# Stick-breaking attention beside a convolution: a scan with two factors per step, and a third PSUM bank for projection tiles

### What does this kernel compute?

```python
# SEQ = 2048, D_MODEL = 1024, 16 heads of 64, blocks of 128 queries
def _stick_breaking_attention(q, k, v):
    # A[t,s] = sigmoid(l_ts) * prod_{s<j<t} (1 - sigmoid(l_tj)),  s < t
    for start in range(0, seq, Q_BLOCK):
        logits = einsum('bqhd,bkhd->bhqk', qf[:, start:end], kf[:, :end])
        log_not_beta = where(mask, log_sigmoid(-logits), 0.0)
        later = cumsum(log_not_beta, axis=3, reverse=True) - log_not_beta
        weights = where(mask, exp(log_sigmoid(logits) + later), 0.0)
        outs.append(einsum('bhqk,bkhd->bqhd', weights, vf[:, :end]))

def _hybrid_layer(x, ...):
    h = x @ w_in                       # q, k, v, z_sb, c_val, c_gate, z_cv, g_sb, g_cv
    y_sb = (o_sb * silu(z_sb)) @ w_sb_proj
    u = silu(layer_norm(causal_conv(c_val * sigmoid(c_gate))))
    y_cv = (u * silu(z_cv)) @ w_cv_proj
    merged = sigmoid(g_sb) * y_sb + sigmoid(g_cv) * y_cv
    return layer_norm(ALPHA * x + merged @ w_out)
```

### Which lines change?

The scan takes two factors per step: with `mids` the elements 1, 3, 5, ... and `ends` the elements 2, 4, 6, ... of a row, it computes `state = mids * state * ends` in L/2 steps and writes the running product to the even places. A `tensor_tensor` of L/2 elements then multiplies the even places 0, 2, 4, ... with `mids` and writes the odd places. Both operands of the scan are now f32 in SBUF with a step of two elements, where the second was a zero in PSUM read with a step of zero; both operands of the product lie in SBUF too. GpSimd waits for the product (`s_mid`). PSUM bank `po[1]`, which held the zero, becomes the third bank of `pj`.

```diff
-        pj = [po[2][:, :], po[3][:, :]]
-        czero = po[1][:, 0:1]
+        pj = [po[2][:, :], po[3][:, :], po[1][:, :]]
...
-        s_cz = sem("s_cz")
+        s_mid = sem("s_mid")
...
# GpSimd
-                    e.wait_ge(s_pix0, g + 1)
                     for hh in range(2):
-                        e.wait_ge(s_scan, 2 * g + hh + 1)
+                        e.wait_ge(s_mid, 2 * g + hh + 1)
...
# TensorE
-                                    if len(done) >= 2:
-                                        bank_wait(e, done[-2])
-                                    pe_gemm(e, (s, kind, tc, t4), pj[len(done) % 2], wt, hT3, t4)
+                                    if len(done) >= 3:
+                                        bank_wait(e, done[-3])
+                                    pe_gemm(e, (s, kind, tc, t4), pj[len(done) % 3], wt, hT3, t4)
...
# ScalarE
-                                pacc = pj[nt % 2]
+                                pacc = pj[nt % 3]
...
# VectorE
-                e.memset(czero, 0.0).then_inc(s_cz, 1)
-                e.wait_ge(s_cz, s + 1)
                 for n in range(NSL):
                     g = s * NSL + n
                     L = slot_len(n)
-                    zb = bass.AP(tensor=czero.tensor, offset=czero.offset, ap=[list(czero.ap[0]), [0, L]])
                     e.wait_ge(s_sig, QK_END[g])
                     for hh in range(2):
-                        e.tensor_tensor_scan(out=PiX[n][:, hh, 1:L + 1], data0=PiX[n][:, hh, 1:L + 1], data1=zb,
-                                             initial=1.0, op0=ALU.mult, op1=ALU.max).then_inc(s_scan, 1)
+                        ends = free_ap(PiX[n][:, hh, :], 2, [[2, L // 2]])
+                        mids = free_ap(PiX[n][:, hh, :], 1, [[2, L // 2]])
+                        e.tensor_tensor_scan(out=ends, data0=mids, data1=ends,
+                                             initial=1.0, op0=ALU.mult, op1=ALU.mult).then_inc(s_scan, 1)
+                    e.wait_ge(s_pix0, g + 1)
+                    for hh in range(2):
+                        mids = free_ap(PiX[n][:, hh, :], 1, [[2, L // 2]])
+                        e.wait_ge(s_scan, 2 * g + hh + 1)
+                        e.tensor_tensor(out=mids, in0=free_ap(PiX[n][:, hh, :], 0, [[2, L // 2]]), in1=mids,
+                                        op=ALU.mult).then_inc(s_mid, 1)
```

### What does the profiler show before the change?

How to read it: one execution, slowest core, us unless ns; L and a number is a source line. 1 busy time by engine, 2 the same in 40 slices (tenths; PEclk the granted TensorE clock), 3 DMA queues, 4 the chain that set the end, 5 groups by cost and what they waited for, 6 DMA issues and landing times.

```text
span 2530.9 us, 40146 instructions; the slowest of 8 cores (2487.3 to 2530.9 us)
## 1 busy us (share of the span) xinstructions
PE 2019.2 (80%) x11912; PEld 932.6 (37%) x11912; DVE 1872.9 (74%) x1336; ACT 1210.5 (48%) x1719; POOL 1838.2 (73%) x1383
## 2 busy tenths in 40 slices
PE   5977777767776898889939777787677769979996
PEld 3433333333333343334414333333333334434442
DVE  4478889889888455548873888998788865545588
ACT  3655555645654233622236665666456632346122
POOL 3468888888788377747843788988798875766576
PEclk9988888888898899999969888998888889999998
DMA  8458897997799353575664679977896875535763
GB/s 169 68 90 146 146 142 132 145 157 122 130 152 169 59 105 78 97 208 153 171 186 72 104 139 161 157 133 130 148 149 119 155 139 91 93 69 106 213 194 118
DMA packets 762864, 336.27 MB, mean 133 GB/s; under 512 B 689409, under 2 KB 722177, under 8 KB 762656
## 3 DMA queue, kind: packets, MB, share of 16 engines
q1 hardware_dynamic: 606944, 249.76, 46.8%
q0 software_dynamic: 124800, 50.34, 17.8%
q10 hardware_dynamic: 30912, 33.61, 4.6%
HBM read 182.63 MB, written 58.72 MB: 95 GB/s over the span
## 4 chain that ended last, share of the span: by engine, by line
PE 54%; DMA 14%; issue 8%; SPq 7%; ACT 6%; DVE 5%; POOL 4%; ACTq 1%; POOLq 0%; DVEq 0%
PE po L659 23%; DMA R<-U 9%; PE lg L659 7%; SPq L485 6%; PE po L699 4%; PE po L765 4%; ACT U L946 4%; PE po L834 4%; PE lg L858 3%; PE lg L729 3%; DVE U L1098 3%; POOL U L594 2%; PE lg L795 2%; PE po L795 2%; DMA U<-gates 2%
## 5 line engine op out<-in xcount | busy, mean ns | idle before, releaser
L1098 DVE TENSOR_TENSOR_SCAN U<-U,po 128x1536 f32<-128x1536 f32 (+15 forms) x512 | 1190.1, 2398 | 200.5 <-ACT U L946 200.2
L594 POOL TENSOR_TENSOR U<-U 128x1536 bf16<-128x1536 f32 (+15 forms) x512 | 1015.6, 1998 | 180.8 <-DVE U L1098 132.5
L946 ACT ACTIVATE U<-lg 128x1024 f32<-128x1024 f32 (+3 forms) x640 | 545.5, 901 | 38.3 <-PE lg L735 20.1
L659 PE MATMUL po<-hT,wsA 128*128 128x512 bf16 x2176 | 552.8, 408 | 10.4 <-ACT U L915 6.5
L765 PE MATMUL po<-R 128*64 128x256 bf16 (+1 forms) x2304 | 177.4, 309 | 210.9 <-DMA R<-U 197.3
L729 PE MATMUL lg<-U 64*128 64x512 bf16 (+3 forms) x1280 | 224.1, 375 | 141.1 <-ACT U L946 138.2
L659 PEld LDWEIGHTS po<-hT,wsA 128*128 128x128 bf16 x2176 | 211.5, 103 | 292.1 <-issue 93.7
L659 PE MATMUL po<-hT,U 128*128 128x512 bf16 x1024 | 265.4, 409 | 0.0
L765 PEld LDWEIGHTS po<-R 128*64 128x64 bf16 x2304 | 146.5, 126 | 238.9 <-issue 237.5
L659 PE MATMUL lg<-hT,wsA 128*128 128x512 bf16 x896 | 202.6, 384 | 8.1 <-POOL U L599 6.0
L433 POOL DMA_DIRECT2D wsA<-w_in x96 | 88.0, 918 | 149.5 <-PE lg L659 114.0
(11 more groups left out here) (109 smaller groups left out, 2459.1 us busy)
## 6 DMA issues: line engine op xcount, KB each, us to landing
U<-x SPq DMA_DIRECT2D x64, 512.0 KB, 8.0
U<-gates SPq DMA_DIRECT2D x64, 512.0 KB, 4.7
wsA<-w_in POOLq DMA_DIRECT2D x96, 256.0 KB, 6.5
gates<-sg ACTq DMA_DIRECT2D x64, 256.0 KB, 3.8
gates<-R ACTq DMA_DIRECT2D x64, 256.0 KB, 3.5
y<-U SPq DMA_DIRECT2D x32, 512.0 KB, 6.2
U<-w_in POOLq DMA_DIRECT2D x8, 1024.0 KB, 11.2
u_phases<-U SPq DMA_DIRECT2D x16, 512.0 KB, 5.8
```

The source lines that it names most:

```text
L594: e.tensor_tensor(out=dst, in0=src[0], in1=src[1], op=ALU.subtract).then_inc(s_sub, 1)
L659: ins = e.matmul(out=acc, lhsT=wt[:, kc, :], rhs=rhs3[:, kc, t4 * 512:(t4 + 1) * 512], start=(kc == 0), stop=(kc == NCH - 1))
L946: e.activation(out=PiX[n][:, :, 1 + p_ * 512: 1 + p_ * 512 + m], in_=lg[nqk % 2][:, :].rearrange("p (h k) -> p h k", h=2)[:, :, 0:m], func ...
L1098: e.tensor_tensor_scan(out=PiX[n][:, hh, 1:L + 1], data0=PiX[n][:, hh, 1:L + 1], data1=zb, initial=1.0, op0=ALU.mult, op1=ALU.max).then_in ...
```

### How fast was the old version?

| | |
|---|---|
| runs | 2530.39, 2531.46, 2575.07 us; median 2531.46 us |
| span of the profiled execution, slowest core | 2530.9 us |
| the other cores | 2487.3 to 2524.9 us |
| attention stages in the span | about 137 to 825 us and 1385 to 2070 us |
| busy in the second attention stage (685 us) | PE 511.32, VectorE 594.51, ScalarE 397.35, GpSimd 572.52 us |
| scans (L1098), all 512 | 1190.1 us on VectorE |
| subtractions (L594), all 512 | 1015.6 us on GpSimd |
| gate products (L558), 64 + 64 | 42.6 + 42.6 us on GpSimd |
| f32 `tensor_tensor` of 512 elements on VectorE, one operand in PSUM (L1155) | 674/676/693 ns (min/median/max) |

### Did it help?

New time over old: 1.2247, so slower.

The changed kernel is slower: the ratio to the kernel before is 1.2247 (95% interval 1.2180 to 1.2314). The five runs lie between 3088.09 and 3235.44 us with a median of 3146.38 us; the upper three were disturbed runs, with one die or both at a lower clock, and the ratio leaves them out: 2530.39 us, the median of the kernel before over five runs, times 1.2247 is 3099 us. The profiled execution has a span of 3110.7 us.

The account below looks back on a forecast made before the run. VectorE and GpSimd taking turns were to bound both attention stages: 465 + 508 + 43 = 1016, with handing over 1040 us a stage, 352 above 688; twice that, 2531 + 704 = 3235 us, range 3100 to 3340.

Parts of the forecast that it names:

- Less own work on VectorE: Attention stages: half-length scans about 300 us instead of 595, plus product about 165; VectorE's own work falls to about 465 us.
- Scan, product, subtraction and gate product one after the other: Attention stages: scan and product exclude GpSimd's subtractions and gate products, 465 + 508 + 43 = 1016 us a stage.
- handing over: Attention stages: switching between VectorE and GpSimd raises the summed 1016 us to 1040 us a stage.
- The base: Attention stages before the change, taken as 688 and 685 us; the forecast adds 352 us to 688, twice.
- The best case named for the other side: Attention stages: scan and product share with GpSimd; stage about 650 us, kernel about 2455 us; faster given 0.04.
- The case between: Attention stages: only the product excludes GpSimd, 165 + 551 = 716 us a stage, kernel about 2590 us; no separate chance.
- The third PSUM bank: Projection tiles in the attention stages: a third bank can't help, since TensorE then has slack.

### Why the direction and cause were right, and the size was too large

**The main cause.** Before, the scan read one operand from SBUF and the other, a zero, from PSUM; after, the scan and the new product read both from SBUF, and such VectorE instructions and GpSimd's subtractions exclude each other in time. With nothing but the zero of the old kernel moved from PSUM to SBUF the kernel took 1.333 times as long. With the second operands of the changed scan and product moved back to a zero in PSUM, and its bank taken back from the projection tiles, the loss of 22.5 per cent fell to 0.35 per cent (1.0035, interval 1.0000 to 1.0071), though the chain of semaphores, the steps of two elements and the lengths stayed.

**Less own work on VectorE: right.** The prediction put scan and product at 465 us a stage instead of 595. With PSUM operands, so that nothing blocks them, they showed 473 us in the first stage. Its sum has a slip that costs little: at the stated 1.31 us for 1024 elements the product's half of 278,528 elements makes 178 us and not 165; the product took 171 us a stage.

**Scan, product, subtraction and gate product one after the other: right.** The prediction inferred this from four instructions in another stage, where a VectorE instruction with two SBUF operands stretched from 1.3 to 3.3 us beside a GpSimd addition. The same stage holds the contrast: the f32 instruction at L1169 (512 elements), with one of its two tensors in PSUM, takes 0.66 to 0.69 us all 64 times, and the one at L1178 (1024 elements), with both in SBUF, takes from 1.29 to 3.30 us. The Trainium skill says the same: page "SBUF — State Buffer", section "Who interferes with whom", has a VectorE instruction with two SBUF inputs contend with a GpSimd instruction that reads SBUF, not with one that only writes it. The trace agrees on both halves: the subtraction grew from a mean of 1998 to 2695 ns, while GpSimd's 254 memsets of two elements took at most 0.12 us in both kernels.

**The size: the term that failed.** The prediction said 1040 us a stage and 3235 us; the stage took 949 and 948 us, and the kernel about 3099 us, just below the range of 3100 to 3340. The step that failed is the sum of the stage: it added up whole instruction times (465 + 508 + 43 = 1016 us) and then put 24 us for handing over on top, some 90 us too much. The two stages that were measured fit a smaller sum, in which only the part of an instruction that streams elements excludes the other engine. By the shortest and the longest form of each, run without blocking, the pace and the fixed part are (busy time of all 32, divided by 32; half length and PSUM operand are from the run with both second operands in PSUM):

| instruction | shortest form, us | longest form, us | pace, ns per element | fixed, us |
|---|---|---|---|---|
| scan, half length, PSUM operand | 7.3/32 for 64 | 71.4/32 for 1024 | 2.09 | 0.09 |
| product, PSUM operand | 5.7/32 for 64 | 37.3/32 for 1024 | 1.03 | 0.11 |
| subtraction, kernel before | 12.1/32 for 128 | 115.1/32 for 2048 | 1.68 | 0.16 |

One pair of heads has 17,408 keys over its sixteen slots, and a key costs 2 heads x (2.09/2 + 1.03/2 + 1.68) = 6.48 ns of streaming. Eight pairs make 902 us. The 64 gate products of a stage, at 0.67 - 0.16 = 0.51 us each, add 33: 935 us against the 949 measured. The fixed parts, 832 instructions of about 0.1 us, some 90 us a stage, are then hidden behind the other engine instead of being added to it: whole times, at the 473 us that were measured for VectorE, would make 1024. The same counting for the old kernel with its zero in SBUF gives 8 x 17,408 x 7.54 ns + 33 = 1083 us, and 1084 were measured (1087 with the last subtraction). That the fixed parts are hidden is read from these sums; no run isolates them. The last stage of the kernel before points the same way. GpSimd's addition, 2.35 us alone, ends 2.22 us after the VectorE instruction that it waited for (2497.84 to 2500.06 us); the next one on VectorE (L1185), 1.26 us alone as the line below shows, ends 1.09 us after that addition (2501.15 us).

```profile
2506.76 1.26 DVE L1185 SCALAR_TENSOR_TENSOR U<-U,mv,wsA 128x1024 f32<-128x1024 f32 x1
```

**The base: too long, and it hid part of the miss.** The stages before were taken as 688 and 685 us. From the first scan to the last subtraction they are 682 and 670 us on that core, the slowest, and 656 to 671 us on the others. From a base of about 664 us the forecast would have been 2531 + 2 x (1040 - 664) = 3283 us, so the two errors partly cancelled, which is luck. What was measured fits: 2 x (948 - 664) = 568 us, and 3099 - 2530 = 569 us.

**The best case named for the other side (2455 us, a stage of 650): it would not have come.** With contention out of the way and VectorE 120 us a stage lighter the kernel took the same time as before. VectorE's busy time of 595 in 667 us looked like the bound and wasn't; most of what it saved became waiting. In the chain that ended last, VectorE's scans had 3.9 per cent of the first stage of the kernel before on its slowest core and 17.0 per cent on core 0. With both operands in PSUM scan and product had 2.4 per cent, GpSimd's subtractions 7.5, TensorE's projection tiles 23.0, the transposing DMAs 18.7 and their issue 7.0. By that chain the stage hangs mainly on TensorE's tiles and the transposes, and not on the two engines that the prediction took to be near the bound; whether a faster one of these would shorten it was not tried.

**The case between, exclusion by the product alone (716 us a stage, 2590 us): near, but not by its sum.** With only the product's two operands in SBUF a stage took 716 to 725 us and the kernel 2635.60 us. The sum of 165 and 551 us again adds whole times and leaves the scans out; by pace alone product, subtraction and gate product make 644 us. The kernel came out 46 us above the forecast, which fits a base that was too long here too.

**The third PSUM bank: right, worth nothing here.** With two banks for the projection tiles and all else as changed the fastest run was 3089.45 us, beside 3088.09 us, and the stage 949 us both times.

### What carries over to other kernels?

Before halving an instruction's length, look at where its operands lie: an operand in PSUM that seems a curiosity can be what lets VectorE and GpSimd run side by side. Where all the work of two engines excludes each other, forecast the stage as the sum of elements times pace, and leave the fixed part of each instruction out. Where only part of it does, that sum is too low: for the product against GpSimd alone it is 8 x 17,408 x 4.39 ns + 33 = 644 us, and 716 to 725 us were measured, as the scans still have to be fitted in. And an engine that is 89 per cent busy is not yet the bound: look at its share in the chain that ended last, and try what happens when its work is made smaller, with everything else as it was.

### What did the runs show of the hardware that was not expected?

- A second operand of a single f32 per partition, read with a step of zero, blocks GpSimd as a real tensor does: scans went from a mean of 2398 to 3963 ns and subtractions from 1998 to 3448 ns when it moved from PSUM to SBUF.
- The time of a blocked instruction contains its waiting. In the changed kernel the busy time of VectorE (935 of 949 us) and GpSimd (816 us) adds up to 1751 us in a stage where they take turns, and the product shows 847 ns in one kernel and 1485 in another, depending on which instruction before it had already waited.
- Taking turns some 800 times a stage cost little for the hand-over itself: 948 us measured against 935 us of pure streaming, and the 13 us between them include the start and the end of the stage.
